# Query chunks of an expert layer loaded ahead of the first gather, and remainders moved from GpSimd to VectorE

**Profile.** The page is one execution under the profiler, slowest core; times in us unless marked ns, Lnnn a source line. Parts: engine busy times, 40 slices in busy tenths (PEclk is TensorE's granted clock), DMA queues, the critical chain, the costliest instruction groups (busy, mean ns, idle before and its releaser), DMA issues.

```text
span 1191.0 us, 13209 instructions
## 1 busy us (share of the span) xinstructions
PE 1055.9 (89%) x3792; PEld 663.2 (56%) x3792; DVE 808.8 (68%) x1678; ACT 613.6 (52%) x1347; POOL 323.5 (27%) x287
## 2 busy tenths in 40 slices
PE   6999999999999999988989988877768787878787
PEld 5788878888878877875445444423223332333232
DVE  4763667765555588878597786766776677667754
ACT  6464554554545466835554655445444444544353
POOL 1000000100000000024345544454545444544441
PEclk9999999999999999999989999999999998999999
DMA  8453337955625754629999999999999999999997
GB/s 318 143 187 131 124 124 241 315 177 185 200 91 177 249 190 150 206 100 418 416 421 421 421 421 422 422 420 421 421 422 412 408 423 422 422 421 422 422 414 290
DMA packets 95681, 369.49 MB, mean 310 GB/s; under 512 B 6593, under 2 KB 30153, under 8 KB 62993
## 3 DMA queue, kind: packets, MB, share of 16 engines
q0 software_dynamic: 38464, 273.46, 55.5%
q1 hardware_dynamic: 57168, 95.44, 24.1%
HBM read 367.81 MB, written 1.06 MB: 310 GB/s over the span
## 4 chain that ended last, share of the span: by engine, by line
PE 49%; DMA 21%; DVE 15%; issue 7%; POOL 4%; ACT 4%; POOLq 0%; DVEq 0%; SPq 0%; ACTq 0%
DMA uv_ring<-in_peer_uv,expert 21%; PE gemm L1592 11%; PE gemm L1594 11%; PE gemm L1593 11%; PE gemm L2001 10%; DVE uv_ring L1492 4%; POOL uv_ring L464 4%; PE trb L1586 2%; DVE w_lo L951 1%; PE mmb L1672 1%; DVE hit L1480 1%; DVE hit L1482 1%; DVE picked L1483 1%; ACT w_hi L513 1%; ACT diag L909 1%
## 5 line engine op out<-in xcount | busy, mean ns | idle before, releaser
L2001 PE MATMUL gemm<-uv_ring,diag 128*128 128x512 f32 x1024 | 494.2, 626 | 109.9 <-ACT diag L909 109.5
L1492 DVE CUSTOM_DVE_ANT_0 uv_ring<-uv_ring,xn 128x1024 f32<-128x1024 f32 x256 | 310.0, 1223 | 148.2 <-DMA uv_ring<-in_peer_uv,expert 147.8
L2001 PEld LDWEIGHTS gemm<-uv_ring,diag 128*128 128x128 f32 x1024 | 191.1, 197 | 388.2 <-ACT diag L909 214.7
L464 POOL DMA_INDIRECT uv_ring<-in_peer_uv,expert x256 | 306.7, 1198 | 334.5 <-PE gemm L2001 294.4
L951 DVE TENSOR_TENSOR w_lo<-raw,w_hi 128x1024 fp32r<-128x1024 f32 (+1 forms) x184 | 193.3, 1062 | 149.1 <-ACT w_hi L513 148.7
L513 ACT ACTIVATE w_hi<-raw 128x1024 fp32r<-128x1024 f32 (+1 forms) x184 | 168.6, 928 | 180.9 <-PE gemm L1594 178.3
L1592 PE MATMUL gemm<-w_hi,hT_hi 128*128 128x512 f32 (+1 forms) x592 | 243.3, 411 | 13.0 <-DVE w_lo L951 12.7
L1594 PE MATMUL gemm<-w_hi,hT_lo 128*128 128x512 f32 (+1 forms) x592 | 228.5, 386 | 0.0
L1593 PE MATMUL gemm<-w_lo,hT_hi 128*128 128x512 f32 (+1 forms) x592 | 228.3, 386 | 0.0
L903 ACT ACTIVATE hid_g<-hid,scales 128x1 f32<-128x1 f32 x256 | 75.0, 293 | 290.6 <-DVE hid L1492 288.9
L1592 PEld LDWEIGHTS gemm<-w_hi,hT_hi 128*128 128x128 f32 x592 | 111.9, 189 | 42.1 <-DVE w_lo L951 14.1
(11 more groups left out here) (244 smaller groups left out, 861.7 us busy)
## 6 DMA issues: line engine op xcount, KB each, us to landing
raw<-in_w_in SPq DMA_DIRECT2D x31, 1024.0 KB, 5.1
raw<-in_w_gate SPq DMA_DIRECT2D x22, 512.0 KB, 4.0
raw<-in_w_up SPq DMA_DIRECT2D x22, 512.0 KB, 4.9
raw<-in_w_down SPq DMA_DIRECT2D x22, 512.0 KB, 3.3
raw<-in_w_out SPq DMA_DIRECT2D x8, 1024.0 KB, 5.1
raw<-in_peer_w_query SPq DMA_DIRECT2D x8, 1024.0 KB, 5.1
uv_ring<-in_peer_uv,expert POOLq DMA_INDIRECT x258, 13.6
raw<-in_w_ret_o SPq DMA_DIRECT2D x4, 1024.0 KB, 5.1
```

The lines of the kernel that those rows point to most:

```text
L464: nc.gpsimd.indirect_dma_start(out=uv_ring[k % RING][:, 0:width], out_offset=None, in_=peer_uv, in_offset=bass.IndirectOffsetOnAxis(ap=exp ...
L1492: V.tensor_tensor_reduce(out=u_row, in0=u_row, in1=xn[:, b, :], scale=1.0, scalar=0.0, op0=ALU.mult, op1=ALU.add, accum_out=hid[par][:, k: ...
L2001: last = nc.tensor.matmul(gemm[2 * b + n][:], diag[k % 4][:], uv_ring[k % RING][:, D + n * CHUNK:D + (n + 1) * CHUNK], start=(begin and k ...
```

**Starting point.**

- time, median of 3 runs: 1193.6 us (1193.54 to 1194.08)
- the profiled execution's own time: 1192.74 us
- its span: 1191.0 us
- PE busy: 1055.9 us (89%)
- DVE busy: 808.8 us (68%)
- ACT busy: 613.6 us (52%)
- POOL busy: 323.5 us (27%)
- DMA, software queue (the gathers, most of it): 273.46 MB
- DMA, hardware queue: 95.44 MB

**Reference program.**

```python
def block(xb):                                    # 128 tokens
    q = (xb @ w_query).reshape(128, 8, 2, 128)    # w_query: 1024 x 2048
    sc = jnp.einsum('thpd,hpkd->thpk', q, sub_keys)
    s_top, i_top = lax.top_k(sc, 16)
    cand = s_top[:, :, 0, :, None] + s_top[:, :, 1, None, :]
    cand_idx = i_top[:, :, 0, :, None] * 128 + i_top[:, :, 1, None, :]
    best, pos = lax.top_k(cand.reshape(128, 8, 256), 16)
    eidx = jnp.take_along_axis(cand_idx.reshape(128, 8, 256), pos, axis=-1)
    g = jax.nn.softmax(best, axis=-1)
    h = jax.nn.gelu(jnp.einsum('thkd,td->thk', expert_u[eidx], xb))
    return jnp.einsum('thk,thkd->td', g * h, expert_v[eidx])
```

**Modification.**

- `w_hi` and `w_lo` become one buffer, `w_both`. Query chunk 2 is loaded to a buffer of its own, `late_raw`, and chunk 3 to the halves of `w_both` that chunk 1 no longer uses, in quarters. The place comes from a DMA scratch cut to 4096 bytes a partition and from small tensors laid into `late_raw`.
- The remainders of query chunk 0 (head 1's part) are made by VectorE, after the choice of head 0's experts, no longer by GpSimd.
- TensorE's product of that part for tile 1 is put between the first rows.
- At the start, the gains come with the transposed input in one load, the first loads are cut smaller and put in another order, and sixteen products of the identity run on TensorE first.
- At the end, VectorE adds the right halves of the last two rows, and TensorE the left halves.

```diff
+        query_hi_at = at("query_hi", AT_RAW + 4096, [P, 4, 2, CHUNK], f32r)
+        late_raw = at("late_raw", AT_LATE, [P, 4, 2, CHUNK])
+        last_raw = at("last_raw", AT_W, [P, 2, 4, 1024])
...
-            for half in range(2):
-                sp.wait_ge(first_lo_ready, 2 * half + 2)
-                sp.wait_ge(lo_ready, 4 * M_SECOND + 2 * half + 2)
-                load_query(2, half)
-            for half in range(2):
-                sp.wait_ge(lo_ready, 4 * (M_SECOND + 1) + 2 * half + 2)
-                load_query(3, half)
+            for q in range(4):
+                if q == 3:
+                    sp.wait_ge(mm_filled, MM["first_s"] + 1)
+                load_quarter(2, q, third_landed)
+            for q in range(4):
+                if q < 3:
+                    sp.wait_ge(w_used, 3 * (M_SECOND - 1) + q + 1)
+                else:
+                    sp.wait_ge(g_filled[1], C_OUT2 + 2)
+                load_quarter(3, q, fourth_landed)
...
-            query_remainders(0, range(4))
...
             select(0, 0, part=(1, 2, 3))
+            for q in range(4):
+                query_lo(0, q)
             out2_row(1, 0)
...
-            dve.wait_ge(lo_ready, 4 * (M_SECOND + 1))
...
+            for n in range(WARM):
+                nc.tensor.matmul(trb[0][:, 0:P], ident[:], ident[:], start=True, stop=True)
             product_at(0, ready=first_columns)
...
-            for q in range(4):
-                second_part(q, 1)
...
-                    for n in range(2):
+                    for n in range(1 if last_head and k >= APART else 2):
+                        last_row = (APART - 1 if n else TOPK - 1) if last_head else TOPK - 1
...
+            add_rows(0, 0, begin=True, after={0: second(0), 1: second(1), 2: second(2), 3: second(3), 6: turned(0, 1), 7: part(1, 0, 0), 8: scored(0, 1),
+                                              9: part(1, 1, 0), 11: part(1, 2, 0), 13: part(1, 3, 0), 15: turned(1, 0)})
...
+                me.link(V.scalar_tensor_tensor(out=right, **weighed(APART)))
+                dve.wait_ge(row_free, RING + 2 * ROWS - 2)
+                me.link(V.tensor_tensor(right, gemm[3][:], right, ALU.add))
+                V.scalar_tensor_tensor(out=xn[:, 1, CHUNK:D], **weighed(APART + 1)).then_inc(out_ready, 1)
+                dve.wait_ge(half_added, 1)
+                V.tensor_tensor(xn[:, 1, 0:CHUNK], gemm[2][:], x_sb[:, 1, 0:CHUNK], ALU.add).then_inc(out_ready, 1)
...
-    nc = bacc.Bacc("TRN2", target_bir_lowering=False, num_devices=1)
+    nc = bacc.Bacc("TRN2", target_bir_lowering=False, num_devices=1, dynamic_dma_scratch_size=4096)
```

More of the change, by code:

```diff
@@ L8, in two_block_kernel @@
 def two_block_kernel(
-    nc, x, x_t, gain_cols, w_in, att_sinks, w_att_o, w_ret_o, w_out, norm_ffn, w_gate, w_up, w_down,
+    nc, x, x_t, w_in, att_sinks, w_att_o, w_ret_o, w_out, norm_ffn, w_gate, w_up, w_down,
     final_norm, ln_mix_g_2, w_in_2, gmlp_norm_g_2, gmlp_ws_t, rel_bias_2,
@@ L86, in two_block_kernel @@
     SCORE_JOBS = [(0, 0, 4), (0, 4, 4), (1, 0, 2), (1, 2, 2), (1, 4, 2), (1, 6, 2)]
-    G_RET, G_BS, G_Q, G_K, G_MIX, G_COLS = 0, 8, 16, 17, 18, 26
+    G_RET, G_BS, G_Q, G_K, G_MIX, G_COLS = 0, 8, 16, 17, 18, 32
     SC_MIX, SC_AQ, SC_FFN, SC_FINAL, SC_IN2, SC_PEER, SC_COLS = 0, 2, 4, 6, 8, 10, 12
@@ L94, in two_block_kernel @@
     APART = TOPK - 2
+    WARM = 16
     ctx = ExitStack()
@@ L111, in two_block_kernel @@
         AT_SPARE = AT_ARENA + ARENA
-        SLAB = AT_SPARE + 2 * D
+        AT_LATE = AT_SPARE + 2 * D
+        AT_W = AT_LATE + 4096
+        SLAB = AT_W + 8192
         slab_at = nc.sbuf_base + (-nc.sbuf_base) % 32
@@ L120, in two_block_kernel @@
         x_sb = sb("x_sb", [P, TB, D])
-        xn = sb("xn", [P, TB, D])
+        gains_xT = sb("gains_xT", [P, G_COLS + TB * D])
+        gains = gains_xT[:, 0:G_COLS]
+        xn = gains_xT[:, G_COLS:G_COLS + TB * D].rearrange("p (b d) -> p b d", b=TB)
         hT = [sb("hT_hi", [P, KD, S], f32r), sb("hT_lo", [P, KD, S], f32r)]
-        w_split = [sb("w_hi", [P, 4, 1024], f32r), sb("w_lo", [P, 4, 1024], f32r)]
+        w_both = at("w_both", AT_W, [P, 2, 4, 1024], f32r)
+        w_split = [w_both[:, i] for i in range(2)]
+        last_raw = at("last_raw", AT_W, [P, 2, 4, 1024])
         raw = at("raw", AT_RAW, [P, 2, 2, 2048])
+        query_hi_at = at("query_hi", AT_RAW + 4096, [P, 4, 2, CHUNK], f32r)
+        late_raw = at("late_raw", AT_LATE, [P, 4, 2, CHUNK])
         uv_at = [AT_BIG + 2 * D * i for i in range(4)] + [AT_ARENA + 8192, AT_SPARE, AT_BIG + 10240, AT_ARENA + 2048]
@@ L163, in two_block_kernel @@
         ident = sb("ident", [P, P])
-        gains = sb("gains", [P, G_COLS])
         scales = sb("scales", [P, SC_COLS])
         xT = xn[:].rearrange("p a b -> p (a b)").rearrange("p (k t) -> p k t", k=KD)
-        neg_dist = sb("neg_dist", [P, 2 * P])
-        age = sb("age", [P, P])
-        q_pos = sb("q_pos", [P, P])
+        neg_dist = at("neg_dist", AT_LATE + 3072, [P, 2 * P])
+        age = at("age", AT_LATE + 3328, [P, P])
+        q_pos = at("q_pos", AT_LATE + 3456, [P, P])
         k_age = sb("k_age", [P, 1])
@@ L176, in two_block_kernel @@
         ws_t = at("ws_t", AT_SPARE + 1024, [P, 8, P])
-        rel_ext = sb("rel_ext", [HEADS, 512])
+        rel_ext = at("rel_ext", AT_LATE + 3584, [HEADS, 512])
         rel_dram = nc.dram_tensor("rel_ext_dram", [HEADS, 512], f32)
@@ L223, in two_block_kernel @@
         x_landed, ident_made = [sem("x_landed0"), sem("x_landed1")], sem("ident_made")
-        gains_landed, aux_landed, sinks_landed = sem("gains_landed"), sem("aux_landed"), sem("sinks_landed")
+        aux_landed, sinks_landed = sem("aux_landed"), sem("sinks_landed")
         ffn_landed, late_landed = sem("ffn_landed"), sem("late_landed")
-        xt_landed, w_first = [sem("xt_landed0"), sem("xt_landed1")], sem("w_first")
+        xt_landed, w_first = [sem(f"xt_landed{i}") for i in range(3)], [sem("w_first0"), sem("w_first1")]
         xt_hi, xt_split, scale_ready, ws_masked = sem("xt_hi"), sem("xt_split"), sem("scale_ready"), sem("ws_masked")
@@ L231, in two_block_kernel @@
         first_hi_ready, first_lo_ready = sem("first_hi_ready"), sem("first_lo_ready")
+        third_landed, fourth_landed = [sem(f"third_landed{q}") for q in range(4)], [sem(f"fourth_landed{q}") for q in range(4)]
         w_used = sem("w_used")
@@ L293, in query_raw @@
         def query_raw(n, q, cols):
+            if n == 2:
+                return late_raw[:, q]
+            if n == 3:
+                return last_raw[:, :, q, CHUNK:2 * CHUNK]
             return raw[:, (C_QUERY + n) % 2, q // 2, (q % 2) * 1024:(q % 2 + 1) * 1024].rearrange("p (k n) -> p k n", k=2)[:, :, cols]
@@ L300, in query_main @@
                 return w_split[i][:, q, 0:2 * HEAD_Q].rearrange("p (k n) -> p k n", k=2)
-            return w_split[i][:, q, :].rearrange("p (k n) -> p k n", k=2)
+            return w_both[:, :, q, 0:CHUNK] if i else query_hi_at[:, q]
         FIRST_COLS = slice(0, HEAD_Q)
@@ L319, in load_x @@
                 sp.dma_start(x_sb[:, b, :], x[0, b * P:(b + 1) * P, :]).then_inc(x_landed[b], 16)
-            sp.dma_start(gains[:], gain_cols).then_inc(gains_landed, 16)
             def load_xt(piece, k, n):
-                sp.dma_start(xT[:, k:k + n, :], x_t[:, k:k + n, :]).then_inc(xt_landed[piece], 16)
+                cols = slice(G_COLS + k * S if k else 0, G_COLS + (k + n) * S)
+                sp.dma_start(gains_xT[:, cols], x_t[:, cols]).then_inc(xt_landed[piece], 16)
             def load_first(k, landed):
-                sp.dma_start(raw[:, 0, 0, k * CHUNK:(k + 2) * CHUNK].rearrange("p (k n) -> p k n", k=2),
+                sp.dma_start(raw[:, 0, k // 4, (k % 4) * CHUNK:(k % 4 + 2) * CHUNK].rearrange("p (k n) -> p k n", k=2),
                              w_in[0].rearrange("(k p) n -> p k n", p=P)[:, k:k + 2, 0:CHUNK]).then_inc(landed, 16)
             load_xt(0, 0, 2)
-            load_first(0, w_first)
-            load_xt(1, 2, 6)
+            load_first(0, w_first[0])
+            load_xt(1, 2, 2)
             load_first(2, w_landed[0][0])
+            load_xt(2, 4, 4)
             def half_free(c, half):
@@ L361, in load_down @@
                                  w_down[0].rearrange("(k p) n -> p k n", p=P)[:, ds(kk + half, 1), :]).then_inc(w_landed[par][half], 16)
-            load(0, 0, w_in[0], 0, halves=(1,))
+            load_first(4, w_first[1])
+            load_first(6, w_landed[0][1])
+            load(1, 1, w_in[0], AK, width=256)
             for b in range(TB):
                 load_x(b)
-            load(1, 1, w_in[0], AK, width=256)
             with sp.Fori(0, 5) as i:
@@ L391, in load_query, with load_quarter @@
                              ).then_inc(w_landed[(C_QUERY + n) % 2][half], 16)
+            def load_quarter(n, q, quarter_landed):
+                sp.dma_start(query_raw(n, q, slice(0, CHUNK)),
```

(77 more changed lines are left out.)

2 lines of the change are left out of this document (removed).

**Outcome.** The edit hardly moved the run time (-0.47%).

The changed kernel takes 1188.13 us (median of 5 runs, 1187.95 to 1188.78) against 1194.08 us of the kernel before on the same chip. The ratio is 0.9953, with a 95% interval of 0.9943 to 0.9964. That is 5.9 us faster; 14 us had been forecast, and the time lies 1.1 us above the range.

A forecast was written before the change was run, and what follows sets the result against it. The prediction took a VectorE chain as the limit up to the first gather, then the DMA queues. Its sum, 3.5 + 9 - 2 + 1.5 + 1.5 = 13.5, rounded up to 14 us, gave 1179.5 us, 8 times in 10 between 1173 and 1187.

The forecast's parts named there:

- Shorter choice of experts: Before the first gather: remainders moved from GpSimd to VectorE, behind the choice, bring the first gather about 3.5 us earlier.
- Two query chunks out of the bound stage: Gather stage, bound by DMA queues: loading the third and fourth chunks (4.2 MB, 10 us) ahead saves 9 us.
- less 2 us for a nearly full TensorE: Gather stage: TensorE, busy 19.93 of 20 us, could hand back about 2 us of the chunks' gain.
- Start and end: Start: warming products and smaller first loads, 1.5 us; end: four of twelve matmul records leave for VectorE, 1.5 us.
- The strongest way to the other side: Gathers: quartered DMA scratch holds too few descriptors, GpSimd waits, queues run dry; 1205 us; chance of slower 0.06.

**Why the prediction was too high.**

The change was forecast to save 14 us, to 1179.5 us, and saved 5.9. **The main cause is a cost that the prediction had no term for: the change moves `hT`, the transposed activations that are TensorE's stationary operand, to another place relative to the weights, and the products of `hT` with weights ahead of the expert stage become 2% slower.** The step from one such product of 128x512 to the next rose from 227.8 to 232.4 ns. With `hT` allocated ahead of the tensor that the change widened by 128 bytes, and nothing else altered, the step went back to 227.8 ns and the kernel took 1182.4 us instead of 1188.1. The ratio to the kernel before fell from 0.9953 to 0.9907, which is 5.5 us of 1194.

The trace shows the loss grow. Of the 1,896 weight products of 128x512 ahead of the first gather, 1,584 are products of `hT`. The 201st weight product starts 1.8 us earlier in the changed kernel than in the kernel before, and the 1,801st starts 3.3 us later: 5.2 us are lost between them. With `hT` back in its place the first gather was issued 5.3 us earlier. That it is the relative place was shown in the kernel before: with `hT` and the weights both moved by 128 bytes it took 1195.0 us against 1193.2, and with the weights alone moved 1201.7 us. In the first of these two the products of `hT` with these weights kept their step, and products of which one operand alone had moved went from 226 to 229 ns to about 232.5.

So the step of the prediction that failed is the first term of its sum, that a shorter choice of experts brings the first gather 3.5 us earlier. It took all products ahead of that choice to be as fast as before; the first gather came at 531.43 us in both kernels. The diff showed what moves: the input tensor, declared ahead of `hT`, grew by 32 columns. The prediction read it as a change of loads only.

Point by point, the rest of the sum:

- *Shorter choice of experts, 3.5 us.* The prediction was that VectorE's operations on the choice of head 0's experts run faster once GpSimd no longer makes remainders beside them. That mechanism was right: the operation that GpSimd's subtraction stretched from 0.42 to 1.40 us takes 0.43 us, and the way from the scores to the first gather fell by 3.6 us. The Trainium skill's page "SBUF — State Buffer", section "SBUF: two separate sides", says that a VectorE operation with two SBUF inputs and a GpSimd operation that reads SBUF hold a port pair in turn, each for its whole length; the trace agrees, with 1.40 us beside GpSimd's subtraction and 0.42 without. The size at the end was not right. With the remainders given back to GpSimd, and `hT` in its good place, the kernel lost only 1.6 us. The prediction added this term to that of the query chunks as if the queues stood idle up to the first gather, but with chunk 3 loaded ahead they were carrying it then. Issued 3.6 us earlier, behind chunk 3, the first row took 7.8 us to land and not 5.6, and the queues moved 1.0 MB more from 500 to 540 us, worth 2.5 us. With chunk 3 loaded late the row landed in 5.8 us, though issued as early.
- *Two query chunks out of the bound stage, 9 us, less 2 us for a nearly full TensorE.* The prediction was that both late chunks share the queues with the gathers before the change. This was wrong in what it moved, and that the sum of 7 us came near is luck. Only chunk 3 was ever loaded in the midst of the gathers; chunk 2 had been issued at 526.7 us, ahead of the first gather at 531.4. Putting chunk 3 back alone cost 4.9 us, putting both back 6.2. The 2 us that TensorE was to hand back don't show as such: the DMA share stays at 1.01 or 1.02 in each window from 540 us to the last gathers.
- *Start and end, 1.5 us each.* With chunks and remainders as in the kernel before and `hT` in its good place, 2.8 us of 1193.1 remained for the start, the end and the new order on TensorE: 1190.2 us. The end is 1.6 us shorter by the timeline, counted from the last dot product. How the rest divides was not isolated.
- *The strongest way to the other side*, a DMA scratch too small for the gathers, didn't come. GpSimd's issue of a gather takes 1,182 ns on average, against 1,198 before.

The parts of one chain of runs, each with one part of the change put back, are 2.8 us for start and end, 6.2 for the chunks and 1.6 for the remainders: 10.6 us in all with `hT` in its old relative place, where 13.5 had been summed up. The misplaced `hT` takes 5.5 to 5.7 us of them and leaves 4.9 to 5.1. The changed kernel's 5.9 us come from another series of runs, in which the kernel before was 0.9 us slower. What stays open is why chunk 3 costs 4.9 us where the bytes carried by 540 us make 4.2, why the earlier issue gave 1.6 us where they make 2.5, and where chunk 2's microsecond arises.

**What to carry to other kernels.**

A tensor that is widened moves everything declared behind it: compare the addresses of TensorE's two operands before and after, and look at the step between back-to-back products in a stage that the change is not about. Price a load that is moved out of a bound stage only after looking up when it was issued in the old trace. And for a transfer-bound stage compare what the queues have carried by the time that they are full, not when its first transfer is issued: an issue 3.6 us earlier gave 1.6 us here, as a load sent just ahead was on the queues.

**What the runs showed of the hardware that was not expected.**

Ahead of the expert stage, products of 128x512 in float32r followed each other at 226 to 228 ns on average (up to 230.5 in groups of under 50) where the stationary and the moving operand began at the same place modulo 512 bytes of the partition, and at 232 to 234 ns where they began 128 bytes apart. It was so whichever of the two had moved, and at a granted clock of 1.00. Only a distance of 128 bytes was tried, so the period and the cost at other distances are open, and so is the part of the chip that makes it. The Trainium skill's page "SBUF — State Buffer", section "A bandwidth-pool intuition that's wrong (but worth ruling out)", names a second, independent read port for the weight load, which brings in the stationary operand. With ports of their own one would not expect the relative place of the two operands to matter; here it did by 2%, and the measurement decides.
